# 128 own rows a pass instead of 192, and the further block's weights read in place or brought by one casting indirect DMA

**Profile.** How to read it: one execution, slowest core, us unless ns; L and a number is a source line. 1 busy time by engine, 2 the same in 40 slices (tenths; PEclk the granted TensorE clock), 3 DMA queues, 4 the chain that set the end, 5 groups by cost and what they waited for, 6 DMA issues and landing times.

```text
span 1403.6 us, 31431 instructions; the slowest of 8 cores (1337.1 to 1403.6 us)
## 1 busy us (share of the span) xinstructions
PE 1104.0 (79%) x10327; PEld 748.8 (53%) x10327; DVE 766.3 (55%) x1516; ACT 799.8 (57%) x1290; POOL 566.3 (40%) x668
## 2 busy tenths in 40 slices
PE   3798788788888898788345898888888889888854
PEld 2576455565665665564134565555555556465621
DVE  1788667658777579756422344433443334433437
ACT  1798678467667476755212455544554455555736
POOL 5435113412412204221335566556665665555200
PEclk9999889888899799889668899999999999999979
DMA  9987998999999999909438988777887798777489
GB/s 208 185 132 126 134 164 108 146 116 158 134 113 140 147 121 133 140 3 186 105 113 216 211 209 197 166 176 183 201 212 181 190 211 204 173 165 177 125 287 330
DMA packets 69420, 232.32 MB, mean 166 GB/s; under 512 B 28732, under 2 KB 29180, under 8 KB 50192
## 3 DMA queue, kind: packets, MB, share of 16 engines
q0 software_dynamic: 43600, 127.05, 60.5%
q1 hardware_dynamic: 24944, 103.22, 23.0%
q10 hardware_dynamic: 720, 0.04, 0.0%
HBM read 511.45 MB, written 88.89 MB: 428 GB/s over the span
## 4 chain that ended last, share of the span: by engine, by line
PE 49%; issue 16%; ACT 10%; DMA 10%; DVE 9%; another core or an unknown queue 2%; POOL 1%; DVEq 1%; ACTq 1%; SPq 0%; POOLq 0%
PE psum L1142 9%; PE psum L1124 7%; PE psum L925 6%; PE psum L1113 6%; PE psum L1106 6%; PE psum L1160 3%; DMA win<-w_in_r 2%; DMA xs<-x_blk 2%; PE psum L991 2%; DMA H_scr<-h2b 1%; PE psum L1094 1%; PE psum L1043 1%; DMA xw<-w_gate,widx 1%; DVE acc L1634 1%
## 5 line engine op out<-in xcount | busy, mean ns | idle before, releaser
L925 PE MATMUL psum<-hT,win 128*128 128x256 bf16 x1792 | 244.4, 298 | 28.9 <-DVE hT L1558 9.7
L925 PEld LDWEIGHTS psum<-hT,win 128*128 128x128 bf16 x1792 | 184.8, 107 | 73.4 <-issue 37.2
L1465 ACT CAST xw<-xw 128x2048 bf16<-128x2048 f32 x90 | 170.5, 1895 | 15.7 <-DMA xw<-w_gate,widx 15.6
L1864 DVE TENSOR_TENSOR hmid<-sil,psum 128x768 bf16<-128x768 f32 x32 | 30.5, 954 | 268.9 <-remote 184.9
L1142 PE MATMUL psum<-xw,xoT 128*128 128x512 bf16 x480 | 135.1, 441 | 20.7 <-issue 20.7
L1634 DVE SCALAR_TENSOR_TENSOR acc<-raw,dcw_s,acc 128x256 f32<-128x256 f32 x288 | 133.1, 528 | 16.3 <-ACT acc L1312 14.9
L1124 PE MATMUL psum<-w,hmid 128*96 128x512 bf16 x512 | 124.8, 383 | 17.1 <-DVE hmid L1864 8.8
L1113 PE MATMUL psum<-xbT,w 128*128 128x192 bf16 x1024 | 99.1, 248 | 34.7 <-issue 34.7
L798 POOL DMA_INDIRECT xb<-H_scr,gidx x64 | 106.0, 1657 | 44.5 <-PE psum L1094 22.2
L1484 ACT ACTIVATE sil<-psum 128x768 f32<-128x768 f32 x32 | 25.9, 810 | 164.2 <-remote 122.6
L1857 DVE CAST xw<-xw 128x2048 bf16<-128x2048 f32 x90 | 109.5, 1217 | 7.3 <-DMA xw<-w_up,widx 7.3
(11 more groups left out here) (329 smaller groups left out, 2310.8 us busy)
## 6 DMA issues: line engine op xcount, KB each, us to landing
w<-Wb_scr SPq DMA_DIRECT2D x45, 1024.0 KB
w<-w_gate POOLq DMA_DIRECT2D x17, 1024.0 KB
w<-w_up POOLq DMA_DIRECT2D x17, 1024.0 KB
w<-w_down POOLq DMA_DIRECT2D x17, 1024.0 KB
Wb_scr<-w_gate POOLq DMA_DIRECT2D x15, 1024.0 KB, 13.3
Wb_scr<-w_up POOLq DMA_DIRECT2D x15, 1024.0 KB, 16.2
Wb_scr<-w_down POOLq DMA_DIRECT2D x15, 1024.0 KB, 20.5
xs<-x_blk SPq DMA_DIRECT2D x8, 1024.0 KB, 10.7
```

The source lines that it names most:

```text
L925: mm = e.matmul(ps(bk, TB, TB * j), lhsT=win[:, i0 + j, kc, :], rhs=hT[:, par, kc, :], start=(kc == 0), stop=(kc == 7))
L1465: e.copy(out=wov[:, 4096 * c + lo:4096 * c + hi], in_=stage[:, 4096 * c + lo:4096 * c + hi]).then_inc(s_cA, 1)
```

**Timings so far.**

- time, median of 3: 1404.22 us (1401.81 to 1513.92)
- profiled execution: 1405.18 us, its span 1403.6 us on the slowest core
- spans of the cores: 1337.1 to 1355.0 us on die 0; 1400.4, 1403.6, 1351.9, 1400.7 us on die 1
- busy, share of the span: PE 79%, PEld 53%, ACT 57%, DVE 55%, POOL 40%
- DMA queue of GpSimd (q0): 43600 packets, 127.05 MB, 60.5% of 16 engines' span
- DMA queue of SyncE and ScalarE (q1): 24944 packets, 103.22 MB, 23.0%
- packets under 512 B: 28732 of 69420

**Computes.**

```python
N_GROUPS, EXPERTS_PER_GROUP, N_EXPERTS, TOP_K, EXPERT_FF = 4, 8, 32, 2, 512   # D_MODEL 1024
def hier_moe(h, ...):
    group_idx = argmax(h @ router_group_w)                  # one of 4 groups
    top_p, top_local = top_k(softmax(exp_logits of that group), 2)
    gate = group_prob * top_p / sum(top_p)
    ...
    def expert_block(xblk, e):                              # bf16 in both kernels
        return (silu(xblk @ w_gate[e]) * (xblk @ w_up[e])) @ w_down[e]
    # every token: the sum of its two experts' results, each times its gate
x = x + hier_moe(rms_norm(x, ffn_norm_g), ...)
return rms_norm(x, final_norm_g)
```

**Modification.**

- An expert's own pass has 128 rows. Gate and up have 128 moving columns, down has two matmul groups instead of four, each pass has one gather of rows and one scatter of results instead of two.
- There are 32 further passes, one in each iteration `i`. If expert `i` has more than 128 rows, pass `i` takes its second 128 rows and reads the weights of slot `i % 4`. Otherwise it can take a third or later block of some expert with more than 256 rows, whose weights one indirect DMA casts to bf16 into one of three tiles. TensorE reads the byte place from a register, so every further matmul has an address that is computed while the kernel runs. Indices are out of bounds, and are skipped, where nothing is to be brought.
- The fp32 staging tile and the casts on ScalarE and VectorE are gone. There are four weight slots, and PSUM banks and `sil` are doubled, so gate and up no longer wait for the evictions of the expert before.
- The list of further rows is needed in iteration 0, not 2. In the last stage the results of all 16 tiles have places of their own, and the residual is loaded from iteration 29 on.

```diff
-CAP = 192
-NOV = 30
-NSLOT = 3
+NSLOT = 4
+NWO = 3
+RP = 128
+OWN = 12288
 # PE, own pass
-                    mm = e.matmul(ps(fc // 2, CAP, (fc % 2) * CAP), lhsT=wgt[s][0][:, kc, fc * 128:(fc + 1) * 128], rhs=xbT[:, par, kc, :], start=(kc == 0), stop=(kc == 7))
+                    mm = e.matmul(ps(2 * par, 128, fc * 128), lhsT=wgt[s][0][:, kc, fc * 128:(fc + 1) * 128], rhs=xbT[:, par, kc, :], start=(kc == 0), stop=(kc == 7))
 # PE, further pass
+        def chosen(w, c, k):
+            return ew[:, bass.ds(w + (4096 * c + 512 * k), 512)]
+            e.wait_ge(d_wo2[o % NWO], 16 * (o // NWO + 1))
                 for kc in range(8):
-                    mm = e.matmul(ps(bk), lhsT=xoT[:, kc, :], rhs=w[:, kc, :], start=(kc == 0), stop=(kc == 7))
+                    mm = e.matmul(ps(bk), lhsT=xoT[:, kc, :], rhs=chosen(w, c, kc), start=(kc == 0), stop=(kc == 7))
 # PE, order
+            place = e.alloc_register("place%d" % i)
+            e.reg_load(place, wsel[0:1, i:i + 1])
             gate_up(i)
+            if i == 0:
+                turn(1); down(0, 0); down(0, 1); more_turn(0); more_gate_up(0, w); more_hturn(0)
+            else:
+                more_gate_up(i, w)
+                if i + 1 < NE:
+                    turn(i + 1)
+                down(i, 0); more_hturn(i); down(i, 1)
+            if i + 1 < NE:
+                more_turn(i + 1)
+            more_down(i, w)
 # GpSimd, weights of a further block
-            e.indirect_dma_start(out=stage[:, 4096 * c:4096 * c + 4096], out_offset=None, in_=w_mat[c], in_offset=bass.IndirectOffsetOnAxis(ap=widx[:, o:o + 1], axis=0), bounds_check=last_row, oob_is_err=False).then_inc(d_st[c], 16)
+            if o >= NWO:
+                e.wait_ge(s_eP, EUSE[("OD1", o - NWO)] + 1)
+            e.indirect_dma_start(out=wov[o % NWO], out_offset=None, in_=w_all, in_offset=bass.IndirectOffsetOnAxis(ap=widx[:, o:o + 1], axis=0), bounds_check=last_row, oob_is_err=False).then_inc(d_wo2[o % NWO], 16)
 # ACT and DVE
-        def cast_part(o, c, lo, hi):
-            e.wait_ge(d_st[c], 16 * (o + 1))
-            e.copy(out=wov[:, 4096 * c + lo:4096 * c + hi], in_=stage[:, 4096 * c + lo:4096 * c + hi]).then_inc(s_cA, 1)
 # SyncE, last stage
+            e.dma_start(out=G1[t], in_=Ys[t * 128:(t + 1) * 128, :]).then_inc(d_g[t], 16)
+            e.dma_start(out=G2[t], in_=Ys[S + t * 128:S + (t + 1) * 128, :]).then_inc(d_g[t], 16)
```

More of the change, by code:

```diff
@@ L218, in expert_uses @@
     for i in range(NE):
[L219 to L231, removed]
+        first, last = [("OG", i, "a"), ("OU", i, "v")], [("OD0", i, "a"), ("OD1", i, "v")]
+        turned = [("T0", i + 1, "a"), ("T1", i + 1, "v")] if i + 1 < NE else []
+        turned_o = [("OT", i + 1, "a")] if i + 1 < NE else []
+        if i == 0:
+            uses += turned + [("D0", 0, "a"), ("D1", 0, "v"), ("OT", 0, "a")] + first + [("OH", 0, "v")] + turned_o + last
+        else:
+            uses += first + turned + [("D0", i, "a"), ("OH", i, "v"), ("D1", i, "v")] + turned_o + last
     return uses
@@ L261, in build @@
     wr_r = din("wr_r", [128, 8, 36]).ap()
-    w_mat = [din("w_" + m, [NE * 128, 4096]).ap() for m in ("gate", "up", "down")]
+    w_all = din("w_all", [NE * 128, OWN]).ap()
     g3_h = din("g3", [D])
@@ L319, in build @@
     d_x1l, d_g3 = sem("d_x1l"), sem("d_g3")
-    d_g1 = [sem("d_g1_%d" % i) for i in range(NG)]
-    d_g2 = [sem("d_g2_%d" % i) for i in range(NG)]
+    d_g = [sem("d_gr%d" % i) for i in range(NT)]
     s_fz, s_cg, s_dg, s_cp, s_cv, s_cva, s_cn, d_out = sem("s_fz"), sem("s_cg"), sem("s_dg"), sem("s_cp"), sem("s_cv"), sem("s_cva"), sem("s_cn"), sem("d_out")
@@ L473, in build @@
     ex = ExitStack()
-    wslot = [sb(ex, "w%d" % s, [128, 3 * 4096], BF16) for s in range(NSLOT)]
+    ew = sb(ex, "ew", [128, GENERAL + NWO * OWN], BF16)
+    wslot = [ew[:, OWN * s:OWN * s + OWN] for s in range(NSLOT)]
     def matrices(w):
@@ L480, in build, with tiles @@
     wgt = [matrices(w) for w in wslot]
[L482 to L489, removed]
+    wov = [ew[:, GENERAL + OWN * k:GENERAL + OWN * k + OWN] for k in range(NWO)]
+    def tiles(v, n):
+        return [v[:, 2 * D * k:2 * D * k + 2 * D].bitcast(F32) for k in range(n)]
@@ L490, in build @@
+    x1 = tiles(wslot[0][:, 16 * 512:OWN], 2) + tiles(wslot[1], 6) + tiles(wov[2], 6) + tiles(wslot[2], 2)
+    rows_of = [wov[0], wov[1], wslot[3]]
+    G1 = [rows_of[t // 6][:, 2 * D * (t % 6):2 * D * (t % 6) + D] for t in range(NT)]
+    G2 = [rows_of[t // 6][:, 2 * D * (t % 6) + D:2 * D * (t % 6) + 2 * D] for t in range(NT)]
+    xb = sb(ex, "xb", [128, NXB, D], BF16)
+    xo = sb(ex, "xo", [128, NXO, D], BF16)
+    xbT = sb(ex, "xbT", [128, 2, 8, 128], BF16)
     xoT = sb(ex, "xoT", [128, 8, 128], BF16)
-    sil = sb(ex, "sil", [128, 2, 2 * CAP], F32)
+    sil = sb(ex, "sil", [128, 2, FF], F32)
@@ L521, in build @@
-    widx = sb(ex, "widx", [128, NOV], I32)
+    nb_b = sb(ex, "nb_b", [32, 3, 128], BF16)
+    hcol = sb(ex, "hcol", [32, 2], F32)
+    ib = sb(ex, "ib", [128, 4, 32], F32)
+    cp = sb(ex, "cp", [32, 32], F32)
+    nv = sb(ex, "nv", [32, 32], F32)
+    ep = sb(ex, "ep", [32, 8], F32)
+    row_i = sb(ex, "row_i", [32, 2], I32)
+    big = osil[:].bitcast(BF16).rearrange("p (a b) -> p a b", b=32)
+    ei = sb(ex, "ei", [128, 2, NE], F32)
+    widx = sb(ex, "widx", [128, NE], I32)
+    wrow = sb(ex, "wrow", [1, NE], F32)
@@ L558, in sp_program @@
             k = 2 * b + t
+            if st == "D" and b == NB - 1 and n == "XS":
+                e.wait_ge(s_Mp, Mp.at(NB - 1, "B1"))
+                e.wait_ge(s_Qp, Qp.at(NB - 1, "Q5"))
+                e.wait_ge(s_Zp, Zp.at(NB - 1, "Z1"))
+                e.wait_ge(s_Gp, Gp.at(NB - 1, "G2"))
+                for c in range(3):
+                    plain_matrix(e, 2, c)
             if n == "XS":
@@ L602, in sp_program @@
-        for t in range(12, NT):
-            e.dma_start(out=x1[:, t, :], in_=x1d[t * 128:(t + 1) * 128, :]).then_inc(d_x1l, 16)
+        e.wait_ge(s_eP, EUSE[("OD1", NE - 1)] + 1)
         for i in range(NYO):
-            e.wait_ge(d_ys[i], 32 * len(range(i, NE, NYO)))
+            e.wait_ge(d_ys[i], 16 * len(range(i, NE, NYO)))
         for i in range(2):
[L608 to L613, removed]
@@ L816, in results_out @@
         def results_out(n):
[L818 to L821 removed]
+            e.wait_ge(s_eA, EDONE[EUSE[("D0", n)]][1])
+            e.wait_ge(s_eV, EDONE[EUSE[("D1", n)]][1])
@@ L833, in pool_program @@
         for r in range(2):
-            e.indirect_dma_start(out=to_i[:, 64 * r:64 * r + 64], out_offset=None, in_=Tv.rearrange("(a r) o -> a (r o)", r=64), in_offset=bass.IndirectOffsetOnAxis(ap=row_i[0:32, r:r + 1], axis=0)).then_inc(d_to, 16)
+            e.indirect_dma_start(out=to_i[:, 64 * r:64 * r + 64], out_offset=None, in_=Tv.rearrange("(a r) o -> a (r o)", r=64), in_offset=bass.IndirectOffsetOnAxis(ap=row_i[:, r:r + 1], axis=0)).then_inc(d_to, 16)
         rows_in(2)
-        for c in range(3):
-            more_weights_in(0, c)
+        more_rows_in(0)
+        more_weights_in(0)
         rows_in(3)
-        more_rows_in(0)
+        e.indirect_dma_start(out=wslot[3], out_offset=None, in_=w_all, in_offset=bass.IndirectOffsetOnAxis(ap=three[:], axis=0)).then_inc(d_wg[3], 16)
         more_rows_in(1)
+        more_rows_in(2)
+        more_weights_in(1)
         for i in range(NE):
             cast = i + NSLOT in CAST_EXPERTS
-            if 0 <= i - 3 < NOV:
-                more_results_out(i - 3)
+            if i:
+                more_results_out(i - 1)
+            if i and i + 2 < NE:
+                more_rows_in(i + 2)
+            if i + 2 < NE:
+                more_weights_in(i + 2)
             if cast:
-                e.wait_ge(s_gate, i + 1)
+                e.wait_ge(s_eP, EUSE[("OG", i)] + 1)
                 casting_matrix(e, i + NSLOT, 0)
-            if 1 <= i - 1 < NOV:
-                more_weights_in(i - 1, 2)
-            if cast:
-                e.wait_ge(s_up, i + 1)
+                e.wait_ge(s_eP, EUSE[("OU", i)] + 1)
                 casting_matrix(e, i + NSLOT, 1)
@@ L854, in pool_program @@
                 rows_in(i + 4)
-            if 1 <= i < NOV:
-                more_weights_in(i, 0)
-                more_weights_in(i, 1)
+            results_out(i)
             if cast:
-                e.wait_ge(s_eP, EUSE[("D3", i)] + 1)
+                e.wait_ge(s_eP, EUSE[("OD1", i)] + 1)
                 casting_matrix(e, i + NSLOT, 2)
-            results_out(i)
-            if i >= 1 and i + 1 < NOV:
-                more_rows_in(i + 1)
-        more_results_out(NOV - 1)
+        more_results_out(NE - 1)
         e.memset(fss[:], 0.0).then_inc(s_fz, 1)
@@ L1092, in turn @@
                 tb = psum[:, bk * 512:(bk + 1) * 512].bitcast(BF16)
-                for kc in range(8):
-                    mm = e.transpose(tb[:, kc * RP:(kc + 1) * RP], xb[:, n % NXB, r, kc * 128:(kc + 1) * 128], ident_b[0:RP, 0:RP])
+                for q in range(4):
```

(148 more changed lines are left out.)

355 lines of the change are left out of this document (149 added, 206 removed).

**Estimate beforehand.** The prediction took TensorE as the bound before and DMA after, at 15.5 to 16 us an iteration. It summed 1404 - 85 - 15 = 1304, leaned to 1295 us for the fourth slot, range 1240 to 1355 in 8 of 10 cases.

**Effect.** Faster: a run takes 6.0% less time than it did.

The kernel after takes 1312.78 us (median of 4, 1310.65 to 1321.42) against 1403.01 us before in the same comparison: ratio 0.9398, 95% interval 0.9315 to 0.948. The profiled execution took 1311.98 us, its span is 1310.4 us, and the spans of the eight cores lie between 1282.5 and 1310.4 us; before they lay between 1337.1 and 1403.6 us. Medians are of all executions, while ratios and the averages over the cores of a die leave out the slow ones, in which one die lagged far behind the other at a lower granted clock or the time was over 1.5% above the fastest of the same kernel, and the averages also those in which that die's clock was 0.84 or less.

What follows compares the result with a forecast made beforehand.

Steps and rivals of the forecast that it cites:

- shorter TensorE work: Expert stage: shorter gate, up, down and transposes save 3.6 us an iteration, 117 us; 105 us net of two further passes.
- TensorE sets the pace: Expert stage before: TensorE, busy 86 to 88 of each 100 us, bounds the 18.6 us iteration, DMA following closely.
- Bound by DMA rather than by TensorE, 15.5 to 16 us an iteration: Expert stage after: DMA, not TensorE, sets the iteration, put at 15.5 to 16 us.
- share of about 0.95: Expert stage after: deeper prefetch fills the DMA queues more, but not above about 0.95 busy.
- 12 to 13 us: Expert stage after: TensorE's time an iteration, below DMA's 15.5 to 16 us.
- saving of about 85 us in the stage: Expert stage: the shorter iterations give back about 85 us over 32 iterations.
- the fourth slot: Weight slots: reason for leaning slightly below the summed 1304 us, to 1295.
- Only skipped rows go: DMA in the expert stage: own weights and rows stay the same bytes; no further weights' bytes move before or after.
- Casts are off the path: ScalarE and VectorE casts do not hold up the kernel, except a 15.15 us wait at the start.
- The rival: Further matmuls: address arithmetic adds 150 ns each, 3.6 us an iteration returns, time about 1400; no separate chance given.
- The start: Kernel start: a 15.15 us wait for skipped weights goes; needing the further list earlier costs about as much.
- the end: Last stage, DMA bound at 0.92 for 74 us: loading more of the residual before it saves about 15 us.

Runs made afterwards that it cites:

- the casts only: Kernel before with all 180 casts and their waits kept and the 90 skipped indirect DMAs left out: 1330.95 us against 1397.11, ratio 0.9543.
- the DMAs only: Kernel before with the 90 skipped DMAs kept and the 180 casts left out, GpSimd waiting for each landing: median 1436.59 us beside 1397.11.
- without the further weights: Kernel before without the 90 skipped indirect DMAs and the 180 casts with their waits, further matmuls reading a tile filled once: 1354.23 us against 1413.76.

**Why the time was inside the range, and which steps were right or wrong.**

The forecast was 1295 us, from 1240 to 1355, and 1312.78 us came. The direction and roughly the size hold, but the main cause is another than the forecast's: it credited shorter TensorE work, and what the runs show is the loss of skipped DMAs.

**The main cause: skipped DMAs in GpSimd's queue.** The kernel before gave out three indirect DMAs an iteration for the weights of a further block. Every row of them was out of bounds and skipped. With these 90 DMAs and the waits for their landing left out, and all casts and all TensorE work kept, the kernel before took 1330.95 us instead of 1397.11 (ratio 0.9543, 0.9456 to 0.9629): 4.6 points, where the whole change brings 6.0. The other way round, with three skipped DMAs an iteration in place of one, the kernel after came to a ratio of 0.9568 instead of 0.9398, and with none to 0.9439. Their number alone is thus worth about 1.3 to 1.7 points in the new order of work. The rest of the 4.6 points their number does not explain. The kernel before also has three slots instead of four, one staging tile, and further matmuls that wait for casts and these in turn for DMAs that landed just before. Which of the three does most was not taken apart, nor were the 1.4 points between 4.6 and 6.0.

The cost has two parts. One is a chain of waits: a cast waits for the landing, and GpSimd waits for the cast before it gives out the next such DMA and what stands behind it. On core 0 of the kernel before the chain of waits stands 10.15 us at 899.86 for such a landing, and GpSimd waited 42.6 us of 860 to 1160 us for casts:

```profile
899.86 10.15 DMA xw<-w_gate,widx
...
POOL xw L814 <- ACT xw L1465: 25.7, 7, 5.8
POOL xw L814 <- DVE xw L1857: 16.9, 3, 9.9
```

The other part is larger and hits mostly one die at a time: holes, in which TensorE is idle inside a run of matmuls with nothing in the trace that it waits for. With the skipped DMAs left out the cores of the die that lagged came down from 1374 to 1319 us on average, those of the other die from 1333 to 1315.

**"TensorE sets the pace" was wrong.** The forecast read that from a TensorE that was busy for 86 to 88 of 100 us. With gate and up at 128 columns and a down group nearly gone, 3.3 us less work in each of 32 iterations, the kernel before took 1396.42 us against 1413.76 (ratio 0.9913): of 105 us of work 12 to 17 us came out as time, and on the die that does not lag the time rose by 12 us. On the slowest core of the kernel before TensorE was idle for 42 of 300 us, 34 of them in holes, so a high busy share did not mean that its work set the time.

**"Bound by DMA rather than by TensorE, 15.5 to 16 us an iteration" was right, a little low.** Measured were 16.1 to 16.5 us, with DMA at 1.00 to 1.01 from 860 to 1160 us. Two runs show the bound: with 56 us of TensorE work put back into the kernel after the stage grew by 10 us, and with the casting DMAs of own weights halved it shrank by 47 us. From the first to the last gate DMA was at 0.78 of 19.4 us before and at 0.96 of 16.5 us after, so its work went from 15.1 to 15.8 us an iteration; the forecast kept it at 15.1 and allowed a share of about 0.95. TensorE's "12 to 13 us" was too low: with less DMA work the kernel after ran at TensorE's pace and took 14.8 us an iteration.

**The saving of about 85 us in the stage came out by luck.** The forecast started from 18.6 us an iteration, and the slowest core took 19.4 from the first to the last gate. Had it started at 18.6, the 16.5 us that were reached would have saved 67 us. The two misses cancel, and 88.6 us were measured. The further 9 us that the forecast took off for the fourth slot had no figure behind them, and no run tested the slot alone; without them it would have said 1304.

**"Only skipped rows go" was named and not priced.** The forecast saw that no further weights are moved and left it at that. By share of the DMA engines it looked right: the packets on GpSimd's queue took 60.5% of 1403.6 us with the skipped DMAs and 63.7% of 1342.5 us without, about 850 us both times. Their cost is elsewhere, in the order of GpSimd's queue, in the waits for landing, and in holes on TensorE.

**"Casts are off the path" was right only in part.** With the DMAs left out and all 180 casts kept the kernel before took 1330.95 us against 1397.11, so the casts by themselves cost nothing that shows. But they are a link in the chain of waits. With the casts left out and the DMAs kept the cores of the die that does not lag took 1317 us on average against 1333; the other die lagged even more, and the median was 1436.59 us. In that run GpSimd waited for each landing itself, so its slowest core does not tell what the casts cost there.

"SBUF — State Buffer" of the Trainium skill (SBUF: two separate sides, the "DVE blocks DMA" trap) says that a copying VectorE in a perf mode locks GpSimd out of a shared port, so that GpSimd's DMAs wait. The trace agrees in direction: a gather of rows took GpSimd 1628 ns in the kernel before and 1911 ns with the casts only, and 977 ns with the casts left out. ScalarE's casts went in the same run, so VectorE's share is not shown alone. With the skipped DMAs gone the longer gathers cost nothing: 1330.95 us is the run that had them at 1911 ns.

**The address arithmetic was a real cost off the path.** The rival was that it brings back the whole gain. A further pass's 24 matmuls take about 7 us instead of 5.2 (1.98, 2.64 and 2.36 us for 8 each, at 970 to 981 us), some 75 ns more for each and not 150. With fixed addresses the kernel after had a ratio of 0.9417, no better than 0.9398, and TensorE waited for rows instead (63.7 us in 300).

**The start came out as forecast, the end in part.** The wait of 15.15 us for skipped weights is gone, and the first iteration is longer, since it now needs the further list: from the first gate to the fourth it took 60.7 us before and 60.1 us after. Behind the last gate's start 10.2 us went where 15 were forecast; DMA is at 0.80 there, no longer at 0.92, and per tile the chain runs through ScalarE and VectorE.

**What to carry to other kernels.**

A DMA that moves nothing was not free here, where it stood in an ordered queue and something waited for its landing: count such DMAs, and the waits behind them, and try the kernel without them before shortening matmuls. A high busy share of TensorE in a window does not say that its work sets the time. Compare a fast and a slow core of one execution: what only the slow one shows is time that the metric, the slowest core, can get back. After a saving, ask at once which engine reaches 1.00; here DMA did, and the next microsecond has to be taken from the bytes of own weights.

**What the runs showed of the hardware that was not expected.**

Skipped rows are counted as HBM reads and took almost no DMA time. The page of the kernel before has

```profile
q0 software_dynamic: 43600, 127.05, 60.5%
...
HBM read 511.45 MB, written 88.89 MB: 428 GB/s over the span
```

and the page of the same kernel without the 90 DMAs has

```profile
HBM read 322.70 MB, written 88.89 MB: 307 GB/s over the span
```

The difference, 188.75 MB, is 90 times 128 rows of 16,384 bytes, and yet GpSimd's queue moved 127.00 MB without them, as against 127.05. With the one skipped DMA of the kernel after left out the count fell from 520.35 to 319.03 MB and the time did not fall; with three smaller ones in its place the count stayed at 520.35 MB and the time rose by some 20 us. So if these reads are made, they are not what the time hung on.

The holes in TensorE's matmul runs have no releaser in the trace. In 860 to 1160 us of the slowest core they came to 34 us in the kernel before, 58 us with TensorE's work cut, 43 us with the DMAs only, 34 us with three skipped DMAs in the kernel after and 18 us in the kernel after itself, and to 0.7 us without the further weights. They come on some cores and not on others that run the same program, mostly on one die at a time. With three skipped DMAs an iteration they come to some 25 us or more on three or four cores of one die, and with none to at most 8 us in two of three kernels. But with the casts only, where no DMA is skipped either, two of the eight cores still had 20 and 26 us of them (core 7, the slowest, 26), so skipped DMAs are not the only thing that brings them. How they come about was not found.
